# Gathering tokens with one fp32 product instead of three bf16 ones

## The chip, the cores and the metric

The kernel runs on one core of one Trainium2 chip. The metric is the device time of one execution in microseconds (us), the median of several runs. Before the change it is 1235.89 us (median of 3 runs, 1235.59 to 1236.54).

## What the kernel computes

One hybrid decoder layer on 256 tokens of width 1024, in fp32: a normalised input goes through a state-space branch and a convolution branch, both are gated and merged, projected by `w_out` and added back. Then comes a mixture of experts, which is the larger part of the time:

```python
hf = rmsnorm(h, norm_ffn_g)                      # 272 tokens, 16 of them dropped at the end
logits = hf @ router_w + router_b                # 32 experts
top_val, top_idx = lax.top_k(logits, 4)          # 4 experts for each token
probs = softmax(top_val)
for e in range(32):
    gu = hf @ w_gate_up[e] + b_gate_up[e]        # (T, 2048)
    g, lin = min(gu[:, :1024], 7), clip(gu[:, 1024:], -7, 7)
    act = g * sigmoid(1.702 * g) * (lin + 1)
    out += combine[:, e:e+1] * (act @ w_down[e] + b_down[e])
return rmsnorm(h + out, norm_final_g)
```

The weights of one expert are 12.6 MB; all 32 are read from HBM once.

## The kernel before, in words

The time falls into three stages.

The **mixer** (the first 230 us) ends with the product by `w_out` (line L1380), done for the first 128 tokens (c = 0) and then for the second 128 (c = 1).

The **routing** (about 230 to 264 us) adds the residual (L1007), transposes the tokens for the router (`residual_cols`, L1355), forms the logits (L1364), squares the tokens for the norm (ScalarE, L678), and on VectorE makes the normalised tokens `hf` (L1019, two instructions for each c), then the top 4 (`choose`, L1028 to L1043) with many small instructions in a row, each of which waits for the one before it. TensorE counts the tokens of each expert (L1495 to L1499), VectorE turns the counts into slots (`posm`, `cur`) and writes the one-hot matrix of the first block (`onehot_for`, L1060). TensorE then starts the first block: the biases (`bias`, L1451), the gather (L1405), and, once ScalarE has copied the gathered columns to `xT` (L694), the gate-up products (L1431), with the plan of the other blocks between them (L1511 to L1529).

The **blocks** (from 246 us): every block takes up to 64 token slots of one expert. There are 35 blocks here: 32 experts, some with more than 64 tokens. In a block TensorE does the gate-up products (64 of them, L1431, in four pairs of rows of the weights), the `middle`, and the down products (32, L1442). The middle holds, in this order on TensorE: the scatter of the block before (L1414), the first half of the gather for the next block, a wait for VectorE's activation (L1129 to L1136), transposes of the activation (L1464) and of the selection (L1468), the second half of the gather, a wait for ScalarE's copy of the transposed activation (`actT_ready`, L702), and then a branch on the parity of the expert to one of two copies of `down`.

The gather forms, for each of 8 groups of 128 features, `tokens^T x onehot`: 128 tokens by 128 features as the weights of TensorE, 64 columns of the one-hot matrix as the moving operand, summed over the two halves of the tokens (c) in PSUM. Before the change the fp32 tokens are held as three bf16 parts whose sum they are, `hp[:, 0..2]`, and so each of the 16 products is done three times. The parts are made once, in the routing: ScalarE casts (L683), GpSimd subtracts (L550), ScalarE casts the rest (L686), GpSimd subtracts again (L554), each in halves of 512 features, for c = 0 and for c = 1. ScalarE's exponentials for the routing weights (L688) come behind its casts.

All weights are loaded by DMAs that SyncE issues in one order. `first_dn(1, 1)` (L365), half of expert 1's down weights, goes to memory that `hf` and the rests `hr` occupy, so it waits for the last of the parts (`parts`). After it SyncE waits for `plan` and `plan_sel` (the plan of the blocks), and then issues each expert's loads as the buffers come free (L442 for gate-up, L448 for down).

Of the kernel before, what the change touches and what calls it, by code (L numbers as in the profile page):

```python
# [23 lines left out]
BF16 = mybir.dt.bfloat16  # L24
I32 = mybir.dt.int32
ALU = mybir.AluOpType
ACT = mybir.ActivationFunctionType
AX_X = mybir.AxisListType.X

P = 128  # L30
D = 1024
KT = D // P
S = 256
ST = S // P
# [10 lines left out]
BS = 64  # L45
# [25 lines left out]
def build(nc, T, out):  # L71
    with ExitStack() as ctx:
# [3 lines left out]
        def sem(name):  # L76
            return ctx.enter_context(nc.semaphore(name))
# [8 lines left out]
        rY, rG, rB, rA = (ring, Y_AT), (ring, G_AT), (ring, B_AT), (ring, A_AT)  # L86
        rC = sb("rC", [P, 4096])
        rD = sb("rD", [P, 3 * QB * L])
        rE = sb("rE", [P, 2 * QB * L])
# [7 lines left out]
        def view(r, at, *dims, rows=P, dt=F32):  # L97
            n = 1
            for d in dims:
                n *= d  # L100
            words = n // 2 if dt == BF16 else n
            if isinstance(r, tuple):
                r, at = r[0], r[1] + at
            v = r[0:rows, at:at + words]
            if dt != F32:
                v = v.bitcast(dt)
            if len(dims) == 2:
                v = v.rearrange("p (a b) -> p a b", b=dims[1])
            if len(dims) == 3:
                v = v.rearrange("p (a b c) -> p a b c", b=dims[1], c=dims[2])  # L110
            if len(dims) == 4:
                v = v.rearrange("p (a b c d) -> p a b c d", b=dims[1], c=dims[2], d=dims[3])
            return v
# [44 lines left out]
        h2 = view(rX, 0, ST, D)  # L158
        gffn = view(rF, 0, D)
        gfin = view(ring, KT * SLOT, D)  # L160
# [2 lines left out]
        bgu = view(rA, 0, 2 * D, rows=96)  # L163
        bg2 = view(rA, 2048, 2 * D, rows=96, dt=BF16)
        bp = view(rW, 0, 2 * D, rows=96, dt=BF16)
        hf = view(rA, 0, ST, D)
        hr = view(rA, 2048, ST, D)
        h2T = view(rD, 0, KT, S)
        hp = view(rC, 0, 3, ST, D, dt=BF16)
        g1 = view(rD, 0, 512)  # L170
        l1 = view(rD, 512, 512)
        sg = view(rD, 1024, 512)
# [5 lines left out]
        slots = view(rE, 1880, 2, BS)  # L178
        blks = view(rE, 2008, NBC)
        tri = view(rE, 2056, EXP, rows=EXP)  # L180
        onehot = view(rE, 0, ST, BS, dt=BF16)
        wsel = view(rE, 64, ST, P)
        selT = view(rE, 320, S)
        ebias = view(rE, 832, 2, P, dt=BF16)
# [42 lines left out]
        ss = sb("ss", [P, 16])  # L227
# [5 lines left out]
        ps = ctx.enter_context(nc.psum_tensor("ps", [P, 8, 512], F32))  # L233
# [11 lines left out]
        sumsq, ms_ready, root, rbc_mm = sem("sumsq"), sem("ms_ready"), sem("root"), sem("rbc_mm")  # L245
# [8 lines left out]
                                                  sem("var_mm"))  # L254
        var_ready, ln_root, ln_ready, conv_act = sem("var_ready"), sem("ln_root"), sem("ln_ready"), sem("conv_act")
        merge_ready, h2_ready, hf_ready = sem("merge_ready"), sem("h2_ready"), sem("hf_ready")
        h2T_act, h2T_dve, part1, rest1, part2, parts = (sem("h2T_act"), sem("h2T_dve"), sem("part1"), sem("rest1"),
                                                        sem("part2"), sem("parts"))
        logit_mm, top1, exps, masks, count_mm, pos_ready = (sem("logit_mm"), sem("top1"), sem("exps"), sem("masks"),
                                                            sem("count_mm"), sem("pos_ready"))  # L260
        plan_tr, plan_cols, plan_mm, plan_sel, plan = (sem("plan_tr"), sem("plan_cols"), sem("plan_mm"),
# [8 lines left out]
        stored, bq_zero, bgu_in, rw_in, bias_parts = (sem("stored"), sem("bq_zero"), sem("bgu_in"), sem("rw_in"),  # L270
                                                      sem("bias_parts"))
        result = [sem(f"result{n}") for n in range(ST)]
# [79 lines left out]
        def _(sp):  # L352
# [29 lines left out]
            for a in range(TG):  # L382
                h = min(SH, TAPS - SH * a)
# [39 lines left out]

            sp.wait_ge(wo_mm, 2 * ST)
            first_dn(1, 0)
            sp.wait_ge(parts, 2 * ST)
            first_dn(1, 1)

            sp.wait_ge(plan, 1)
# [44 lines left out]
        def _(pool):  # L474
            n = [0]
# [66 lines left out]

            nc.gpsimd.memset(selT, 0.0).then_inc(late_consts, 1)
            nc.gpsimd.memset(ysb, 0.0).then_inc(y_ready, 1)

            for c in range(ST):
                for a in range(2):
                    pool.wait_ge(part1, 2 * c + a + 1)
                    at = slice(512 * a, 512 * a + 512)
                    nc.gpsimd.tensor_tensor(hr[:, c, at], hf[:, c, at], hp[:, 0, c, at], ALU.subtract).then_inc(rest1, 1)  # L550
                for a in range(2):
                    pool.wait_ge(part2, 2 * c + a + 1)
                    at = slice(512 * a, 512 * a + 512)
                    nc.gpsimd.tensor_tensor(hp[:, 2, c, at], hr[:, c, at], hp[:, 1, c, at], ALU.subtract).then_inc(parts, 1)  # L554

        @block.scalar
        def _(act):
            n = [0]  # L560
# [13 lines left out]
            for c in range(2):  # L574
                act.wait_ge(x_in[c], 16)
                ins = nc.scalar.activation(junk, xin[:, c, :], ACT.Square, accum_out=ss[:, c:c + 1])
# [96 lines left out]
            for c in range(ST):  # L673
                act.wait_ge(h2_tr, 2 * c + 1)
                nc.scalar.copy(h2T[:, 0:4, c * P:(c + 1) * P], ps[:, 2 * c, :].rearrange("p (k t) -> p k t", t=P)
                               ).then_inc(h2T_act, 1)
                act.wait_ge(h2_ready, 2 * c + 2)
                nc.scalar.activation(hr[:, c, :], h2[:, c, :], ACT.Square, accum_out=ss[:, c:c + 1]).then_inc(sumsq, 1)  # L678
                act.wait_ge(ms_ready, 2 + c)
                nc.scalar.activation(ss[:, 9 + c:10 + c], ss[:, 6 + c:7 + c], ACT.Sqrt).then_inc(root, 1)  # L680
                for a in range(2):
                    act.wait_ge(hf_ready, 2 * c + a + 1)
                    nc.scalar.copy(hp[:, 0, c, 512 * a:512 * a + 512], hf[:, c, 512 * a:512 * a + 512]).then_inc(part1, 1)  # L683
                for a in range(2):
                    act.wait_ge(rest1, 2 * c + a + 1)
                    nc.scalar.copy(hp[:, 1, c, 512 * a:512 * a + 512], hr[:, c, 512 * a:512 * a + 512]).then_inc(part2, 1)  # L686
                act.wait_ge(top1, c + 1)
                nc.scalar.activation(ex[:, c, :], lg[:, c, :], ACT.Exp, bias=rs1[:, c:c + 1]).then_inc(exps, 1)  # L688
                if c == 0:
                    link(nc.scalar.activation(ss[:, 15:16], ss[:, 14:15], ACT.Sqrt))  # L690
# [25 lines left out]
            link(nc.scalar.activation(ss[:, 15:16], ss[:, 14:15], ACT.Sqrt))  # L716
            for c in range(ST):
                act.wait_ge(scattered, 2 * c + 2)
                nc.scalar.activation(hf[:, c, :], ps[:, 4 + 2 * c:6 + 2 * c, :].rearrange("p h n -> p (h n)"), ACT.Square,
                                     accum_out=ss[:, c:c + 1]).then_inc(sumsq, 1)  # L720
            act.wait_ge(ms_ready, 4)
            nc.scalar.activation(ss[:, 9:11], ss[:, 6:8], ACT.Sqrt).then_inc(root, 1)
            act.wait_ge(final_scale, 1)
            nc.scalar.activation(h2[:, 0, :], hr[:, 0, :], ACT.Copy, scale=ss[:, 12:13]).then_inc(result[0], 1)

        @block.vector
        def _(dve):
            n = [0]
# [59 lines left out]
            for c in range(2):  # L788
                ins = nc.vector.tensor_tensor(arow[:, c, :].rearrange("b (g p) -> b g p", g=2),
                                              arow[:, 2 + c, :].rearrange("b (g p) -> b g p", g=2),  # L790
                                              dts.unsqueeze(2).to_broadcast([NB, 2, 64]), ALU.mult)
# [20 lines left out]
            TT = nc.vector.tensor_tensor  # L812
# [336 lines left out]

            dve.wait_ge(sumsq, 4)  # L1150
            dve.wait_ge(fin_in, 16)
            TT(hr[:, 0, :], ps[:, 4:6, :].rearrange("p h n -> p (h n)"), gfin, ALU.mult)
            dve.wait_ge(sumsq, 5)
            nc.vector.tensor_scalar(ss[:, 6:8], ss[:, 0:2], 1.0 / D, EPS_RMS, ALU.mult, ALU.add).then_inc(ms_ready, 1)
            TT(hr[:, 1, 0:512], ps[:, 6, :], gfin[:, 0:512], ALU.mult)
            dve.wait_ge(root, 4)
            dve.wait_ge(ms_ready, 4)
            rsqrt(0, 2)
            nc.vector.engine_nop().then_inc(final_scale, 1)
            nc.vector.scalar_tensor_tensor(h2[:, 1, 512:], ps[:, 7, :], ss[:, 13:14], gfin[:, 512:], ALU.mult, ALU.mult)  # L1160
            nc.vector.tensor_scalar(h2[:, 1, 0:512], hr[:, 1, 0:512], ss[:, 13:14], None, ALU.mult).then_inc(result[1], 1)

        @block.tensor
        def _(pe):
            pe.wait_ge(consts, 7)
            for c, rows, at in ((0, P, META), (1, P, META + P), (2, META, 0)):
                pe.wait_ge(x_in[c], 16)
                for k in range(KT):
                    ins = nc.tensor.transpose(ps[:, k, at:at + rows], xin[0:rows, c, k * P:(k + 1) * P],
                                              ident[0:rows, 0:rows])  # L1170
# [4 lines left out]
            for c in range(4):  # L1175
                ins = nc.tensor.transpose(ps[:, 6, L + NB * c:L + NB * c + NB], arow[:, c, :], ident[0:NB, 0:NB])
            ins.then_inc(disc_tr, 1)
            pe.wait_ge(scales, 3)
            for c, rows, b, at in ((2, META, 0, 0), (0, P, 0, META), (1, P, 1, 0)):
                ins = nc.tensor.matmul(ps[:, b, L + at:L + at + rows], ones[0:rows, :], diag[0:rows, c, 0:rows],  # L1180
                                       start=True, stop=True)
# [218 lines left out]
            def gather(first, until):  # L1400

                for k in range(first, until):
                    for c in range(ST):
                        for part in range(3):
                            ins = nc.tensor.matmul(ps[:, 3, k * BS:(k + 1) * BS], hp[:, part, c, k * P:(k + 1) * P],  # L1405
                                                   onehot[:, c, :], start=(c == 0 and part == 0),
                                                   stop=(c == 1 and part == 2))
                return ins

            def scatter(last=False):  # L1410
# [90 lines left out]

            pe.wait_ge(onehot_ready, 1)
            bias()
            pe.wait_ge(parts, 2 * ST - 1)
            gather(0, KT // 2)
            pe.wait_ge(parts, 2 * ST)
            gather(KT // 2, KT).then_inc(gather_mm, 1)

            pe.wait_ge(blocks_ready, 1)
# [60 lines left out]
```

## Time and profile before the change

| | us |
|---|---|
| median of 3 runs | 1235.89 |
| the profiled execution, its own time | 1235.55 |
| span of that execution, first to last instruction | 1233.8 |
| TensorE busy in it | 1140.0 |
| VectorE / ScalarE / GpSimd busy | 333.5 / 188.7 / 44.5 |

The span is 1.75 us shorter than the execution's own time; what lies around it is not in the trace. In the rows below, times count from the first instruction. PE is a TensorE matmul, PEld its weight load, DVE VectorE, ACT ScalarE, POOL GpSimd, SP SyncE; L1405 is line 1405 of the kernel. PEclk is the granted clock of TensorE as a share of 2.4 GHz: 1.00 is 2.4 GHz, 0.50 is 1.2 GHz.

### The profile page before, as it was taken

The numbers are of one execution on the slowest core, as the hardware profiler recorded it, in microseconds if no ns is written. First come the engines' busy times: TensorE is split into PE (matmuls) and PEld (weight loads), VectorE is DVE, ScalarE is ACT, GpSimd is POOL, SyncE is SP. The second block draws the span as 40 slices with busy tenths as digits, with TensorE's granted clock in tenths as the row PEclk, the third lists the DMA queues.
The fourth block names the chain that finished last, engine by engine and source line by source line (L and its number), as shares of the span: only waits on it lengthen the run. The fifth ranks groups of instructions, "written<-read, shape, count | busy, mean of one in ns | idle before, by whom it ended". The sixth has DMA issues, their size and how long they took to land.

```text
span 1233.8 us, 17729 instructions
## 1 busy us (share of the span) xinstructions
PE 1140.0 (92%) x7148; PEld 530.0 (43%) x7149; DVE 333.5 (27%) x756; ACT 188.7 (15%) x279; POOL 44.5 (4%) x45
## 2 busy tenths in 40 slices
PE   6999999899999998989999999888888999999896
PEld 5877886433333433333334333333333334333332
DVE  7899153631112111111112111111111122111112
ACT  1311230401111111111111111111111111110002
POOL 1002050300000000000000000000000000000000
PEclk8999999899999999999999999999999999999998
DMA  9562562848699999999799999999999799999992
GB/s 266 166 183 93 186 243 103 330 195 367 271 429 430 427 431 426 429 430 399 287 429 429 428 429 428 428 429 429 429 427 428 302 382 430 428 430 428 428 429 89
DMA packets 57398, 436.42 MB, mean 354 GB/s; under 512 B 11056, under 2 KB 27504, under 8 KB 32704
## 3 DMA queue, kind: packets, MB, share of 16 engines
q1 hardware_dynamic: 57248, 436.03, 85.7%
q8 instruction: 16, 0.26, 0.1%
q10 hardware_dynamic: 128, 0.08, 0.0%
q14 instruction: 6, 0.05, 0.0%
HBM read 432.72 MB, written 1.05 MB: 352 GB/s over the span
## 4 chain that ended last, share of the span: by engine, by line
PE 55%; DMA 35%; DVE 8%; issue 1%; ACT 1%; ACTq 0%; SPq 0%; DVEq 0%
DMA ring<-in_w_gate_up 35%; PE ps L1431 25%; PE ps L1442 10%; PE ps L1196 7%; PE ps L1332 2%; PE ps L1380 2%; DVE rD L1136 2%; PE ps L1405 1%; PE ps L1282 1%; PE ps L1344 1%; DVE rD L1133 1%; DVE rD L1129 1%; PE ps L1464 1%; DVE rD L1130 1%; PE ps L1451 1%
## 5 line engine op out<-in xcount | busy, mean ns | idle before, releaser
L1431 PE MATMUL ps<-ring,rD 128*64 128x512 f32 x1664 | 372.7, 597 | 40.1 <-DMA ring<-in_w_gate_up 39.7
L1442 PE MATMUL ps<-ring,rD 128*64 128x512 f32 x1120 | 248.1, 595 | 4.5 <-issue 4.5
L1431 PEld LDWEIGHTS ps<-ring,rD 128*64 128x64 f32 x1664 | 118.2, 137 | 280.7 <-issue 202.3
L1129 DVE TENSOR_SCALAR rD<-ps 128x512 f32<-128x512 f32 x35 | 24.2, 692 | 438.1 <-PE ps L1431 438.1
L1442 PEld LDWEIGHTS ps<-ring,rD 128*64 128x64 f32 x1120 | 80.0, 137 | 145.5 <-issue 144.0
L1196 PE MATMUL ps<-ring 128*128 128x256 f32 (+1 forms) x448 | 103.9, 392 | 1.7 <-DVE ring L809 1.7
L700 ACT ACTIVATE rD<-rD 128x512 f32<-128x512 f32 x35 | 22.0, 630 | 509.0 <-DVE rD L1129 509.0
L1196 PEld LDWEIGHTS ps<-ring 128*128 128x128 f32 x448 | 85.6, 193 | 17.7 <-issue 3.4
L1055 DVE CAST rE<-rE 128x64 bf16 (+1 forms) x36 | 7.0, 196 | 298.2 <-PE ps L1431 297.9
L1414 PE MATMUL ps<-rD,rE 64*128 64x512 f32 x288 | 71.5, 615 | 0.7 <-ACT rD L706 0.7
L1405 PEld LDWEIGHTS ps<-rE,rC 128*128 128x128 bf16 x1728 | 58.3, 99 | 27.7 <-issue 27.3
L1431 PE MATMUL ps<-early,rD 128*64 128x512 f32 x288 | 65.3, 595 | 1.0 <-DMA early<-in_w_gate_up 0.2
L1431 PE MATMUL ps<-late,rD 128*64 128x512 f32 x288 | 65.0, 592 | 0.0
L1405 PE MATMUL ps<-rE,rC 128*128 128x64 bf16 x1728 | 63.5, 195 | 0.0
L706 ACT COPY rD<-ps 128x512 f32<-128x512 f32 x35 | 20.5, 585 | 231.8 <-PE ps L1442 231.8
L1414 PEld LDWEIGHTS ps<-rD,rE 64*128 64x128 f32 x288 | 24.8, 186 | 46.9 <-issue 45.4
L700 ACT ACT_TABLE_LOAD x32 | 41.1, 1283 | 8.2 <-DVEq L1092 7.7
L1464 PE MATMUL ps<-ident,rD 128*128 128x128 f32 x140 | 23.0, 287 | 19.1 <-DVE rD L1136 19.1
L1431 PEld LDWEIGHTS ps<-early,rD 128*64 128x64 f32 x288 | 20.5, 137 | 43.9 <-issue 36.7
L1136 DVE TENSOR_TENSOR rD<-rD 128x512 f32<-128x512 f32 x35 | 36.7, 1047 | 1.2
L1431 PEld LDWEIGHTS ps<-late,rD 128*64 128x64 f32 x288 | 21.3, 136 | 33.4 <-issue 30.4
L702 ACT COPY rD<-ps 128x512 f32<-128x512 f32 x35 | 20.5, 585 | 89.7 <-PE ps L1464 89.7
(328 smaller groups left out, 698.4 us busy)
## 6 DMA issues: line engine op xcount, KB each, us to landing
ring<-in_w_gate_up SPq DMA_DIRECT2D x96, 2048.0 KB, 24.3
ring<-in_w_down SPq DMA_DIRECT2D x64, 2048.0 KB, 20.3
late<-in_w_gate_up SPq DMA_DIRECT2D x16, 2048.0 KB, 26.1
early<-in_w_gate_up SPq DMA_DIRECT2D x16, 2048.0 KB, 30.5
ring<-in_w_in SPq DMA_DIRECT2D x14, 1024.0 KB, 6.6
ring<-in_w_out SPq DMA_DIRECT2D x4, 1024.0 KB, 6.2
ring<-late SPq DMA_DIRECT2D x16, 142.0 KB, 3.2
ring<-in_w_s_lin SPq DMA_DIRECT2D x2, 1024.0 KB, 5.7
```

The lines of the kernel that those rows point to most:

```text
L700: nc.scalar.activation(sg, g1, ACT.Sigmoid, scale=ALPHA).then_inc(sg_ready, 1)
L702: nc.scalar.copy(actT, ps[:, 0, :].rearrange("p (j s) -> p j s", s=P)).then_inc(actT_ready, 1)
L1129: nc.vector.tensor_scalar(g1, ps[:, 0, :], LIMIT, None, ALU.min).then_inc(g1_ready, 1)
L1136: nc.vector.tensor_tensor(g1.rearrange("p (j n) -> p n j", j=4), l1.rearrange("p (n j) -> p n j", j=4), sg.rearrange("p (n j) -> p n j", j ...
L1196: ins = nc.tensor.matmul(ps[:, z % 2, 0:L - n0], w[:, k, (z % 2) * P:(z % 2) * P + P], hT[:, k, n0:L], start=(k == 0), stop=(k == KT - 1))
L1332: ins = nc.tensor.matmul(ps[:, bank(use), g * S:(g + 1) * S], w[:, k, (n % 4) * P:(n % 4) * P + P], ya[:, k, :], start=(k == 0), stop=(k = ...
L1380: ins = nc.tensor.matmul(ps[:, 4 + 2 * c + h, :], merged[:, k, c * P:(c + 1) * P], w[:, k % 2, 512 * h:512 * h + 512], start=(k == 0), sto ...
L1405: ins = nc.tensor.matmul(ps[:, 3, k * BS:(k + 1) * BS], hp[:, part, c, k * P:(k + 1) * P], onehot[:, c, :], start=(c == 0 and part == 0), ...
L1414: ins = nc.tensor.matmul(ps[:, 4 + 2 * c + h, :], selT[64 * h:64 * h + 64, c * P:(c + 1) * P], ysb[64 * h:64 * h + 64, :], start=False, st ...
L1431: ins = nc.tensor.matmul(ps[64 * h:64 * h + 64, a, :], xT[:, k, :], gsl[odd][n][:, at:at + 512], start=False, stop=(k == KT - 1), skip_gro ...
L1442: ins = nc.tensor.matmul(ps[64 * h:64 * h + 64, 2, :], actT[:, k % 4, 64 * (k // 4):64 * (k // 4) + 64], dsl[odd][k // 4][:, at:at + 512], ...
L1464: ins = nc.tensor.transpose(ps[:, 0, j * P:(j + 1) * P], g1[:, j * P:(j + 1) * P], ident[:, :])
```

## The change

The gather reads the fp32 tokens `hf` directly, with a one-hot matrix in fp32. The three parts, the instructions that make them and their semaphores go. `hf` moves to the memory that held the parts, the scratch output of the squares beside it, and the last stage's scaled rows get a name of their own. The load `first_dn(1, 1)` waits for `bias_parts` (the last use of the memory it overwrites) instead of the parts, and TensorE's first gather waits for `hf_ready`.

```diff
-        hf = view(rA, 0, ST, D)
-        hr = view(rA, 2048, ST, D)
+        hf = view(rC, 0, ST, D)
+        squares = view(rC, 2 * D, ST, D)
+        scaled = view(rA, 2048, ST, D)
-        hp = view(rC, 0, 3, ST, D, dt=BF16)
...
-        onehot = view(rE, 0, ST, BS, dt=BF16)
+        onehot = view(rE, 576, ST, BS)
...
             first_dn(1, 0)
-            sp.wait_ge(parts, 2 * ST)
+            sp.wait_ge(bias_parts, 1)
             first_dn(1, 1)
...
-            for c in range(ST):
-                for a in range(2):
-                    pool.wait_ge(part1, 2 * c + a + 1)
-                    at = slice(512 * a, 512 * a + 512)
-                    nc.gpsimd.tensor_tensor(hr[:, c, at], hf[:, c, at], hp[:, 0, c, at], ALU.subtract).then_inc(rest1, 1)
-                for a in range(2):
-                    pool.wait_ge(part2, 2 * c + a + 1)
-                    at = slice(512 * a, 512 * a + 512)
-                    nc.gpsimd.tensor_tensor(hp[:, 2, c, at], hr[:, c, at], hp[:, 1, c, at], ALU.subtract).then_inc(parts, 1)
...
-                nc.scalar.activation(hr[:, c, :], h2[:, c, :], ACT.Square, accum_out=ss[:, c:c + 1]).then_inc(sumsq, 1)
+                nc.scalar.activation(squares[:, c, :], h2[:, c, :], ACT.Square, accum_out=ss[:, c:c + 1]).then_inc(sumsq, 1)
...
-                for a in range(2):
-                    act.wait_ge(hf_ready, 2 * c + a + 1)
-                    nc.scalar.copy(hp[:, 0, c, 512 * a:512 * a + 512], hf[:, c, 512 * a:512 * a + 512]).then_inc(part1, 1)
-                for a in range(2):
-                    act.wait_ge(rest1, 2 * c + a + 1)
-                    nc.scalar.copy(hp[:, 1, c, 512 * a:512 * a + 512], hr[:, c, 512 * a:512 * a + 512]).then_inc(part2, 1)
...
                 for k in range(first, until):
                     for c in range(ST):
-                        for part in range(3):
-                            ins = nc.tensor.matmul(ps[:, 3, k * BS:(k + 1) * BS], hp[:, part, c, k * P:(k + 1) * P],
-                                                   onehot[:, c, :], start=(c == 0 and part == 0),
-                                                   stop=(c == 1 and part == 2))
+                        ins = nc.tensor.matmul(ps[:, 3, k * BS:(k + 1) * BS], hf[:, c, k * P:(k + 1) * P],
+                                               onehot[:, c, :], start=(c == 0), stop=(c == 1))
...
             bias()
-            pe.wait_ge(parts, 2 * ST - 1)
+            pe.wait_ge(hf_ready, 2 * ST - 1)
             gather(0, KT // 2)
-            pe.wait_ge(parts, 2 * ST)
+            pe.wait_ge(hf_ready, 2 * ST)
             gather(KT // 2, KT).then_inc(gather_mm, 1)
```

In the last stage the rows that were written to `hf` and `hr` go to `squares` and `scaled`, with the same instructions.

## Rows read from the trace of the kernel before

**Rows 1.** The page: busy time by engine; a group with count, busy, mean ns, idle before.
```profile
PE 1140.0 (92%) x7148; PEld 530.0 (43%) x7149; DVE 333.5 (27%) x756; ACT 188.7 (15%) x279; POOL 44.5 (4%) x45
...
L1464 PE MATMUL ps<-ident,rD 128*128 128x128 f32 x140 | 23.0, 287 | 19.1 <-DVE rD L1136 19.1
```

**Rows 2.** Windows: length, busy PE, PEld, DVE, ACT, POOL, then PEclk, DMA share, GB/s.
```profile
315.00:580.00 265.00, 246.64 (x1566) 95.82 (x1564) 46.96 (x107) 34.82 (x48) 0.00 (x0) 1.00 0.99 421
585.00:593.00 8.00, 8.00 (x40) 2.80 (x38) 0.00 (x0) 0.00 (x0) 0.00 (x0) 1.00 0.00 0
...
249.00:263.00 14.00, 14.00 (x66) 5.38 (x62) 3.49 (x13) 1.28 (x1) 0.00 (x0) 0.95 0.00 0
```

**Rows 3.** The chain that ended last, 220 to 256: start, length, engine, tile, line, count.
```profile
220.93 1.71 PE ps L1364 x16
...
241.91 1.06 PE ps L1451 x3
242.98 2.69 PE ps L1405 x48
246.32 5.62 PE ps L1431 x16
252.51 3.58 PE ps L1431 x16
```

**Rows 4.** Timeline 236 to 240, GpSimd and VectorE: start, length, engine, line, shapes.
```profile
236.10 0.58 DVE L1033 TENSOR_TENSOR rE<-rE 128x32 f32<-128x32 f32 x1
236.60 1.20 POOL L550 TENSOR_TENSOR ring<-ring,rC 128x512 f32<-128x512 f32 x1
236.61 0.18 DVE L1034 TENSOR_TENSOR rE<-rE 128x32 f32<-128x32 f32 x1
236.92 0.96 DVE L1036 TENSOR_TENSOR_SCAN rE<-ones,rE 128x32 f32<-128x32 f32 x1
237.76 1.15 POOL L554 TENSOR_TENSOR rC<-ring,rC 128x512 bf16<-128x512 f32 x1
238.10 0.86 DVE L1039 SCALAR_TENSOR_TENSOR rE<-rE 128x32 f32<-128x32 f32 x1
238.88 1.15 POOL L554 TENSOR_TENSOR rC<-ring,rC 128x512 bf16<-128x512 f32 x1
239.00 1.08 DVE L1041 TENSOR_TENSOR rE<-rE 128x32 f32<-128x32 f32 x1
```

**Rows 5.** Lines by form: count, busy us, mean ns, idle before.
```profile
L918 DVE TENSOR_TENSOR_SCAN early<-sp_,early 128x136 f32<-128x136 f32 x8 | 2.8, 420 | 0.0
...
L1229 PE MATMUL ps<-rW,ring 128*128 128x128 f32 x32 | 3.8, 278 | 0.0
```

**Rows 6.** Windows around the routing, columns as in Rows 2.
```profile
229.90:233.20 3.30, 2.27 (x20) 1.82 (x17) 1.91 (x8) 1.84 (x4) 0.00 (x0) 1.00 0.97 412
233.30:236.60 3.30, 3.30 (x9) 1.97 (x9) 3.19 (x7) 1.24 (x2) 1.32 (x2) 0.50 1.08 462
236.70:240.00 3.30, 0.64 (x2) 0.00 (x0) 3.16 (x6) 2.72 (x4) 3.30 (x3) 1.00 0.96 377
240.20:250.20 10.00, 8.32 (x71) 4.50 (x73) 2.15 (x15) 0.58 (x1) 0.00 (x0) 0.50 0.76 321
```

**Rows 7.** Timeline of the middle of an even expert's block, 348 to 350.
```profile
348.63 0.66 PE L1464 MATMUL ps<-ident,rD 128*128 128x128 f32 x4 [0.54 <-DVE rD L1136]
...
349.32 0.58 ACT L702 COPY rD<-ps 128x512 f32<-128x512 f32 x1 [2.56 <-PE ps L1464]
...
350.18 0.65 PE L1442 MATMUL ps<-ring,rD 128*64 128x512 f32 x2
```

**Rows 8.** The chain in an odd expert's block: second half of the gather, then biases.
```profile
323.16 0.70 PE ps L1405 x24
323.86 0.24 issue
...
331.19 0.43 PE ps L1451 x4
```

More of the change, by code:

```diff
@@ L256, in build @@
         merge_ready, h2_ready, hf_ready = sem("merge_ready"), sem("h2_ready"), sem("hf_ready")
-        h2T_act, h2T_dve, part1, rest1, part2, parts = (sem("h2T_act"), sem("h2T_dve"), sem("part1"), sem("rest1"),
-                                                        sem("part2"), sem("parts"))
+        h2T_act, h2T_dve = sem("h2T_act"), sem("h2T_dve")
         logit_mm, top1, exps, masks, count_mm, pos_ready = (sem("logit_mm"), sem("top1"), sem("exps"), sem("masks"),
@@ L718, in _ @@
                 act.wait_ge(scattered, 2 * c + 2)
-                nc.scalar.activation(hf[:, c, :], ps[:, 4 + 2 * c:6 + 2 * c, :].rearrange("p h n -> p (h n)"), ACT.Square,
+                nc.scalar.activation(squares[:, c, :], ps[:, 4 + 2 * c:6 + 2 * c, :].rearrange("p h n -> p (h n)"), ACT.Square,
                                      accum_out=ss[:, c:c + 1]).then_inc(sumsq, 1)
@@ L723, in _ @@
             act.wait_ge(final_scale, 1)
-            nc.scalar.activation(h2[:, 0, :], hr[:, 0, :], ACT.Copy, scale=ss[:, 12:13]).then_inc(result[0], 1)
+            nc.scalar.activation(h2[:, 0, :], scaled[:, 0, :], ACT.Copy, scale=ss[:, 12:13]).then_inc(result[0], 1)
         @block.vector
@@ L1151, in _ @@
             dve.wait_ge(fin_in, 16)
-            TT(hr[:, 0, :], ps[:, 4:6, :].rearrange("p h n -> p (h n)"), gfin, ALU.mult)
+            TT(scaled[:, 0, :], ps[:, 4:6, :].rearrange("p h n -> p (h n)"), gfin, ALU.mult)
             dve.wait_ge(sumsq, 5)
             nc.vector.tensor_scalar(ss[:, 6:8], ss[:, 0:2], 1.0 / D, EPS_RMS, ALU.mult, ALU.add).then_inc(ms_ready, 1)
-            TT(hr[:, 1, 0:512], ps[:, 6, :], gfin[:, 0:512], ALU.mult)
+            TT(scaled[:, 1, 0:512], ps[:, 6, :], gfin[:, 0:512], ALU.mult)
             dve.wait_ge(root, 4)
@@ L1160, in _ @@
             nc.vector.scalar_tensor_tensor(h2[:, 1, 512:], ps[:, 7, :], ss[:, 13:14], gfin[:, 512:], ALU.mult, ALU.mult)
-            nc.vector.tensor_scalar(h2[:, 1, 0:512], hr[:, 1, 0:512], ss[:, 13:14], None, ALU.mult).then_inc(result[1], 1)
+            nc.vector.tensor_scalar(h2[:, 1, 0:512], scaled[:, 1, 0:512], ss[:, 13:14], None, ALU.mult).then_inc(result[1], 1)
         @block.tensor
```

## The prediction, on record before the result

> **What bounds the kernel now.** I read the page first: TensorE is busy 92% of the span [rows 1], so the eye goes to TensorE, but the windows say that most of the span belongs to the DMA queues. From 315 to 580 us they run at 421 GB/s with a share of 0.99 while TensorE has idle time [rows 2]. Between such stretches lie places where the DMAs stand still: 249 to 263 (the plan of the blocks is not there yet), and 585 to 593 (buffers full) [rows 2]; there are a few more like the second. Hence the path: TensorE and the routing until the loads of expert 1 go out at about 263, one or two blocks more of TensorE until the queues run full, then the queues, with a block or two of TensorE at each standstill and at the end. By the chain and these windows I count about 8 block middles that set the end, of 35. What is won before 263 moves everything behind it; what is won or lost in a block's middle counts about 8 times.
>
> The chain then shows the routing: small VectorE instructions until 240, the biases 241.91, the first gather 242.98, gate-up from 246.32 [rows 3]. The timeline of the same stretch shows why it is slow: three of VectorE's instructions on 128x32 elements take 0.96, 0.86 and 1.08 us, and each ends 50 to 80 ns after a GpSimd subtraction does (237.88 after 237.80; 238.96 after 238.91; 240.08 after 240.03). A fourth, 0.58 us, ends 0.08 us after the next subtraction has started; L1034, of the same kind as it, took 0.18 us [rows 4]. So VectorE stands behind GpSimd's subtractions, which are the ones that the change takes out.
>
> **The change part by part.**
>
> *The subtractions go.* Without them I take L1033 and L1041 at 0.18 us, as L1034 [rows 4]. The scan L1036 lies between 0.18 and 0.35 us (eight scans of 136 columns in 2.8 us [rows 5]), and L1039 between 0.18 and 0.30; I take 0.22 for both, near the small end because 32 columns are nearer to L1034. Saved: 0.40 + 0.74 + 0.64 + 0.90 = 2.68 us (2.5 to 2.8). It is all on the path: each waits for the one before it, and TensorE, done with its earlier work 0.64 us after 236.70 [rows 6], waits for the counts. With 2.65 us the biases start at 239.26. The same saving for the first 128 tokens is hidden by TensorE's projection. ScalarE's casts and GpSimd's own time hide nothing and block nothing else on the path.
>
> *The first gather.* Before: 48 bf16 products in 2.69 us, 56 ns each, at half clock; in a block at full clock 24 take 0.70, 29 ns each [rows 3, 8]. After: 16 fp32 products with 128x128 weights and 64 columns, a form that the trace lacks. With 32 columns 16 take 1.71 us, 107 ns each [rows 3]; with 128 columns 32 are busy 3.8 us, 119 ns each with their tail [rows 5]. Both ends are close, so the weight load sets the pace and 64 columns cost about 110 ns, 215 ns at half clock. Below it can't be under 107; above, if load and columns did not overlap (a 128-column form costs no more than 119, so columns alone are at most 60 for 64), 170 ns. Cost of the first gather: 16 x 0.215 = 3.44 us at half clock, +0.75; 1.76 at full clock.
>
> *The clock.* It was high at 236.70 to 240.00, with TensorE nearly idle, and low from 240.2 to 250.2 [rows 6]. If it falls when it did, at about 240.1, the biases run at full clock (0.43 us [rows 8] in place of 1.06), ending at 239.69; 0.4 us of the gather, 3.5 products, runs at full clock, 12.5 at 215 ns: end 242.8. The copy to `xT` puts 0.65 us between gather and gate-up (245.67 to 246.32 [rows 3]): gate-up at 243.4, 2.9 us earlier. If it falls before the biases: 239.26 + 1.06 + 3.44 + 0.65 = 244.4, 1.9 us earlier. I take the middle, 2.4. The clock came back 4 us after gate-up began; I assume the same distance. The first sixteen gate-up products took 5.62 us, a later sixteen 3.58 [rows 3], so up to 2 us are open here, and about 1 us the other way.
>
> *The gather in the blocks.* The first half is 8 x 0.11 = 0.88 us where 0.70 was, in front of a wait for VectorE of 19.1 / 35 = 0.55 us [rows 1]: hidden. The second half decides more. In an even expert's block the down products started 1.55 us after the transposes (348.63 to 350.18), 0.28 after ScalarE's copy (end 349.90) [rows 7]; The gather's 0.70 us [rows 8] began by 349.48 at the latest; 0.88 us from there end at 350.36, 0.18 late, and less if it was done before the copy and its first weight load runs under the transposes. So 0 to 0.2 us. In an odd one 0.24 us lay between gather and down already [rows 8]: nothing. Were load and columns not overlapped, 8 x 0.17 = 1.36 us: +0.5 and +0.4 us. I take 0.05 in every second one of 8: +0.2, and, since the DMA queue takes back part of a late block, +0.1.
>
> *The rest.* `first_dn(1, 1)` goes out some 9 us earlier. The queues are full until 248 (shares 0.97, 1.08, 0.96 [rows 6]), it stands behind the same loads, and its data are first needed by block 1's down products near 298: nothing; SyncE's next instruction waits for the plan either way. The fp32 one-hot costs VectorE at most a few hundredths of a microsecond once; in the blocks VectorE waits for TensorE there. The moved scratch buffers change no instruction.
>
> Sum: 2.4 - 0.1 = 2.3 us off the profiled execution, 1235.55 to 1233.25; the median lies 0.34 above that execution, so 1233.6.
>
> **The rivals.**
>
> *The clock stays high.* The change closes most of TensorE's idle time between 237.3 and 240.4. Then biases 0.43, gather 1.76, copy 0.65: gate-up at 242.1, 4.2 us earlier, and its first sixteen products cost 3.6 in place of 5.6: 6.2 us off, 1229.7. For it: that idle time lies just before the fall. Against it: the clock also fell at 233.2 after a stretch in which TensorE was busy for 2.27 of 3.30 us [rows 6], and the new stretch, with its small products and a gather that waits for weight loads, is thinner than that one. The Trainium skill's page "TensorE: Matmul & The Clock Gate", section "HAM oscillation — how this bites in real kernels", ties the fall to gaps in which TensorE waits; by that rule this rival is the forecast, and the trace agrees with it at 240.1 but not at 233.2. Chance 0.15.
>
> *The gather gives it back.* If load and columns add up (170 ns), the eight middles cost up to 4 x 0.5 + 4 x 0.4 = 3.6 us and the first gather 1 us more; the queues take back half, and about 0 is left: 1235.5. For it: no row has this form; against it: the 32- and 128-column forms agree. Chance 0.15.
>
> *Slower: the clock falls inside the blocks.* Where 24 products kept the array's columns busy (29 ns for 64 columns), the fp32 ones leave it half empty behind the weight loads, twice in a middle, beside 0.55 us of waiting. A stretch at half clock as at 233.3 to 236.6 costs half of its 3.3 us, 1.7 us [rows 6]. If it hits all 8 middles on the path: +13.6 - 2.3 = +11, 1247. It decides from two of them on, and the kernel is measurably slower from three. Against it: the clock is 1.00 over all of 315 to 580, with waits for DMA in it [rows 2]. Chance 0.08.
>
> **How the numbers follow.** The forecast's own case has 0.62, from 1 us less to 3.4 us less (1232.4 to 1234.9). About 0.2% of the time, 2.5 us, is what a measurement of this kernel tells from no change. Of the 0.62, 0.27 lies beyond 2.5 us saved, since the two falls of the clock give 1.8 and 2.8 and the stretch behind them is open; with the high clock's 0.15 that makes 0.42 faster. The same: 0.35 of the forecast and 0.13 of the gather that gives it back, 0.48. Slower: 0.08 and 0.02 of the costs unseen, 0.10. The range 1229.4 to 1236.8 takes in the high clock at one end and the gather that gives it back, with 1 us of cost on top, at the other; outside lies the clock falling in the blocks.
>
> **What would show it.** L1036, L1039 and L1041 of the second half near 0.2 us, and the counts' products at about 237.8; if they stay near 1 us, the reason was not GpSimd. Sixteen L1405 in 1.7 to 3.5 us, and starts 107 to 115 ns apart at full clock in the blocks; 170 would be the second rival. The clock's low stretch from about 240 to about 247 (forecast), absent (first rival), or low shares behind 300 us (third). The distance from transposes to down products 1.55 to 1.75 us in even blocks, 1.8 in odd ones. The plan's loads at about 260 in place of 263; if they go out there and the end doesn't move as much, the path through the DMA queues was read wrongly.

## The result and the profile after

The changed kernel takes 1248.88 us (median of 4 runs, 1248.75 to 1248.96) against 1236.22 before (median of 4): a ratio of 1.0103, 95% interval 1.0085 to 1.012. It is 12.7 us slower; the forecast was 2.3 us faster, and the time lies outside the range. The profiled execution took 1248.83 us, with a span of 1247.1 (1233.8 before).

The page after (busy time and share by engine; then the group of the gather with count, busy, mean ns, idle before):

```profile
PE 1206.7 (97%) x6572; PEld 603.1 (48%) x6573; DVE 329.2 (26%) x756; ACT 183.7 (15%) x271; POOL 35.0 (3%) x37
...
L1385 PE MATMUL ps<-rE,rC 128*128 128x64 f32 x1152 | 143.4, 279 | 0.0
```

The group of the gather on the page before was:

```profile
L1405 PE MATMUL ps<-rE,rC 128*128 128x64 bf16 x1728 | 63.5, 195 | 0.0
```

1728 records are 36 gathers of 48. The changed source has 16 products in a gather, which would be 576; the trace has 1152, 36 times 32. Each fp32 product is issued as two matmuls. The same holds for the counts of gate-up and down products given for the kernel before: 64 and 32 are matmuls of a block, for 32 and 16 products in the source. Below, a number of fp32 matmuls is always one of the trace. The group of the gather is busy 80 us longer.

Where that lands is in the chain that ended last. After, in the routing and in one block (start, length, engine, tile, line, count):

```profile
240.42 7.04 PE ps L1385 x32
248.12 6.26 PE ps L1410 x16
254.95 3.58 PE ps L1410 x16
...
323.93 1.92 PE ps L1393 x8
325.85 1.93 PE ps L1385 x16
328.44 1.73 PE ps L1385 x16
330.17 7.02 PE ps L1421 x32
```

The first three lines are the gather, the first sixteen gate-up matmuls and the second sixteen. Against [rows 3] the gather starts 2.56 us earlier (240.42 for 242.98), but takes 7.04 us in place of 2.69, so that gate-up starts 1.8 us later (248.12 for 246.32) and its second sixteen 2.44 later (254.95 for 252.51). The other four are the middle of a block, from the scatter of the block before to the down products. The chain holds no VectorE line there any more: TensorE works without a gap, and both halves of the gather are on it.

The starts of the down products of the third, thirteenth, twenty-seventh and last block, before:

```profile
324.11 7.09 PE ps L1442 x32
...
600.48 7.06 PE ps L1442 x32
...
994.63 7.09 PE ps L1442 x32
...
1213.49 7.11 PE ps L1442 x32
```

and after:

```profile
330.17 7.02 PE ps L1421 x32
...
609.06 7.02 PE ps L1421 x32
...
1005.55 7.02 PE ps L1421 x32
...
1226.82 7.04 PE ps L1421 x32
```

The lag is 6.1, 8.6, 10.9 and 13.3 us. 2.4 of it is there before the first block's middle, 3.6 come in the first three blocks, and 2.5, 2.3 and 2.4 more by the thirteenth, the twenty-seventh and the last, which follow the two standstills of the DMAs and the last stretch of the queues. In between the lag does not stand still. It grows where TensorE sets the pace (10.8 us at the seventh block, 13.4 at the seventeenth), and then the DMA queues, running without a pause, take the surplus back (6.9 at the eleventh, 9.8 at the twenty-sixth). What is left in the end, 13.3 - 2.4 = 10.9 us, is that of about nine middles, each longer by about 1.2 us. The nine comes from this division; it is not a list of nine blocks.

The middle after, TensorE and ScalarE's copy of the transposed activation, in the timeline:

```profile
327.61 0.61 PE L1443 MATMUL ps<-ident,rD 128*128 128x128 f32 x4
...
328.25 0.58 ACT L683 COPY rD<-ps 128x512 f32<-128x512 f32 x1 [2.92 <-PE ps L1443]
328.27 1.90 PE L1385 MATMUL ps<-rE,rC 128*128 128x64 f32 x16
330.10 0.65 PE L1421 MATMUL ps<-ring,rD 128*64 128x512 f32 x2
```

Transposes to down products: 2.49 us, where an even block had 1.55 [rows 7] and an odd one 1.8. ScalarE's copy no longer decides: it ends at 328.83, 1.27 us ahead of the down products. The gather does, which they follow at once. Sixteen matmuls in 1.73 us on the chain are 108 ns each, close to the 110 that the prediction used, at twice the number.

VectorE did what was expected of it. Timeline after, the instructions of [rows 4] without GpSimd beside them:

```profile
236.03 0.18 DVE L1014 TENSOR_TENSOR rE<-rE 128x32 f32<-128x32 f32 x1
...
236.45 0.21 DVE L1017 TENSOR_TENSOR_SCAN rE<-ones,rE 128x32 f32<-128x32 f32 x1
...
236.89 0.25 DVE L1020 SCALAR_TENSOR_TENSOR rE<-rE 128x32 f32<-128x32 f32 x1
237.18 0.19 DVE L1022 TENSOR_TENSOR rE<-rE 128x32 f32<-128x32 f32 x1
```

0.58, 0.96, 0.86 and 1.08 us became 0.18, 0.21, 0.25 and 0.19: 2.65 us off, as priced. And the clock after (windows: length, busy PE, PEld, DVE, ACT, POOL, then PEclk, DMA share, GB/s):

```profile
236.70:240.00 3.30, 2.21 (x11) 0.60 (x9) 2.06 (x13) 0.00 (x0) 0.00 (x0) 0.50 1.05 427
240.20:250.20 10.00, 9.65 (x44) 7.88 (x44) 0.77 (x5) 0.58 (x1) 0.00 (x0) 0.50 0.74 315
250.40:253.20 2.80, 2.80 (x8) 0.71 (x6) 0.00 (x0) 0.00 (x0) 0.00 (x0) 0.50 0.00 0
253.60:255.60 2.00, 2.00 (x12) 0.86 (x10) 0.53 (x3) 0.00 (x0) 0.00 (x0) 1.00 0.00 0
...
270.00:600.00 330.00, 326.48 (x1738) 142.25 (x1736) 56.22 (x131) 43.85 (x60) 0.00 (x0) 1.00 0.92 390
```

It is low until 253.4, 3 us later than before, and 1.00 through the blocks. From 236.7 to 240, where the kernel before had 1.00 [rows 6], it is low as well.

### The profile page after: what moved, and what is told of

Its sections match the earlier page's. It is cut to its first block, busy times and chain, and to the rows that moved or that the text cites. A ratio compares the mean times of both kernels' runs of the same rounds, so it can differ in the third digit from the quotient of the medians.

```text
span 1247.1 us, 16561 instructions
## 1 busy us (share of the span) xinstructions
PE 1206.7 (97%) x6572; PEld 603.1 (48%) x6573; DVE 329.2 (26%) x756; ACT 183.7 (15%) x271; POOL 35.0 (3%) x37
## 4 chain that ended last, share of the span: by engine, by line
PE 73%; DMA 23%; DVE 3%; issue 1%; ACT 0%; ACTq 0%; SPq 0%; DVEq 0%
PE ps L1410 30%; DMA ring<-in_w_gate_up 22%; PE ps L1421 14%; PE ps L1385 8%; PE ps L1177 7%; PE ps L1393 4%; PE ps L1313 2%; PE ps L1361 2%; PE ps L1263 1%; PE ps L1325 1%; PE ps L1430 1%; PE ps L1443 1%; DMA ring<-in_ssm_a_im 0%; PE ps L1378 0%; PE ps L1447 0%
## 5 line engine op out<-in xcount | busy, mean ns | idle before, releaser
L1410 PEld LDWEIGHTS ps<-ring,rD 128*64 128x64 f32 x1664 | 117.9, 137 | 252.6 <-issue 216.1
L1385 PEld LDWEIGHTS ps<-rE,rC 128*128 128x128 f32 x1152 | 137.3, 196 | 27.3 <-issue 27.3
L1421 PEld LDWEIGHTS ps<-ring,rD 128*64 128x64 f32 x1120 | 77.2, 137 | 142.4 <-issue 140.0
L1385 PE MATMUL ps<-rE,rC 128*128 128x64 f32 x1152 | 143.4, 279 | 0.0
L1110 DVE TENSOR_SCALAR rD<-ps 128x512 f32<-128x512 f32 x35 | 24.2, 692 | 406.4 <-PE ps L1410 406.4
L1361 PE MATMUL ps<-ring 128*128 128x512 f32 x64 | 28.0, 593 | 0.0
```

The source lines that it names most:

```text
L1110: nc.vector.tensor_scalar(g1, ps[:, 0, :], LIMIT, None, ALU.min).then_inc(g1_ready, 1)
L1361: ins = nc.tensor.matmul(ps[:, 4 + 2 * c + h, :], merged[:, k, c * P:(c + 1) * P], w[:, k % 2, 512 * h:512 * h + 512], start=(k == 0), sto ...
L1385: ins = nc.tensor.matmul(ps[:, 3, k * BS:(k + 1) * BS], hf[:, c, k * P:(k + 1) * P], onehot[:, c, :], start=(c == 0), stop=(c == 1))
L1410: ins = nc.tensor.matmul(ps[64 * h:64 * h + 64, a, :], xT[:, k, :], gsl[odd][n][:, at:at + 512], start=False, stop=(k == KT - 1), skip_gro ...
L1421: ins = nc.tensor.matmul(ps[64 * h:64 * h + 64, 2, :], actT[:, k % 4, 64 * (k // 4):64 * (k // 4) + 64], dsl[odd][k // 4][:, at:at + 512], ...
```

## The experiments

Times are medians; a ratio is against the kernel before, run on the same chip beside it (1235.88 us with the first three, 1236.53 with the last four). A start in a profile is compared with care: by the chains, the product by `w_out`, ahead of which all these kernels are alike, begins between 199.39 us (the changed kernel; 199.46 before) and 201.50 (e4).

**e1: the subtractions gone, the gather as before.** The kernel before without GpSimd's subtractions and ScalarE's second casts; what waited for them (the gather, `first_dn(1, 1)`) waits for the first casts. The diff is shortened.

```diff
-                nc.gpsimd.tensor_tensor(hr..., hf..., hp[:, 0, c, at], ALU.subtract)   # and the second one
...
-                nc.scalar.copy(hp[:, 1, c, ...], hr[:, c, ...])
...
-    matmul(..., hp[:, part, c, k * P:(k + 1) * P], onehot[:, c, :], ...)
+    matmul(..., hp[:, 0, c, k * P:(k + 1) * P], onehot[:, c, :], ...)                  # three times
```

> The kernel before, with GpSimd's subtractions and ScalarE's casts of the rests left out; the gather still does its 48 bf16 products, all of them on the first part (the two smaller parts are left out of the sum). Theory (the loss is the fp32 products; the lock of VectorE behind GpSimd was real): the scan and the two instructions behind it take about 0.2 us each, the first gate-up starts 2.5 to 2.9 us earlier than before, blocks stay at 26.07 and 26.35 us, and the time is 1233.0 to 1234.5 against about 1236.2 before. Rival (what was won on VectorE is given back by a longer low stretch of TensorE's clock, and that is what the change lost): within 1 us of before, or slower.

Measured: 1232.68 us, ratio 0.9976 (0.9967 to 0.9986). The chain of its profiled execution:

```profile
240.61 2.69 PE ps L1391 x48
243.32 0.59 ACT rD L680
243.96 3.65 PE ps L1417 x16
```

and two windows:

```profile
233.30:243.20 9.90, 8.81 (x68) 5.50 (x67) 5.49 (x23) 2.84 (x4) 0.00 (x0) 0.50 1.02 430
243.60:253.00 9.40, 9.04 (x39) 3.31 (x40) 2.75 (x15) 1.59 (x2) 0.00 (x0) 1.00 0.46 195
```

Gate-up starts 2.4 us earlier than before [rows 3], just short of the 2.5 to 2.9 expected, and the time is 0.3 us below its range. In this execution the clock came back at about 243.4, ahead of gate-up, whose first sixteen matmuls took 3.65 us; the range had not reckoned with that. The execution itself took 1230.97, and the ten times lie between 1230.49 and 1234.55. So the first half of the change, alone, is worth about 3 us, in the profiled execution with the help of the early clock. The rival, no gain or a loss, falls: without the fp32 products nothing is given back.

**e2: half of the fp32 products.** The changed kernel, the gather over c = 0 alone.

```diff
-                    for c in range(ST):
+                    for c in range(1):
```

> The changed kernel with the gather over the first 128 tokens alone (the second half of the tokens is left out of the sum): 8 fp32 products in each gather in place of 16. Theory (each fp32 product is issued as two matmuls of 112 ns, so that the 16 that I priced were 32): 16 matmul records in each gather, which is the number that the prediction priced, transposes to down products 1.55 to 1.75 us, blocks of 26.1 to 26.4 us, and a time of 1232.5 to 1235.5. Rival (the fp32 form or the clock costs the time, not the count): low clock until about 254 and a time above 1240.

Measured: 1234.1 us, ratio 0.9983 (0.9974 to 0.9993). It has 576 matmuls for 288 products in the gather, and in one block of its chain:

```profile
294.69 0.84 PE ps L1385 x8
295.53 0.22 issue
295.75 7.09 PE ps L1421 x32
```

The gather's half is 0.84 us for 8 matmuls, and a pause of 0.22 us is back between it and the down products. In an even expert's block the timeline has the transposes and the down products at

```profile
346.61 0.66 PE L1443 MATMUL ps<-ident,rD 128*128 128x128 f32 x4 [0.31 <-DVE rD L1117]
...
348.26 2.80 PE L1421 MATMUL ps<-ring,rD 128*64 128x512 f32 x12
```

1.65 us apart, where the kernel before had 1.55 [rows 7]; an odd one (320.28 to 322.09 in the chain) has 1.81, as before. The clock is back before 248.5, not at 254:

```profile
248.50:253.00 4.50, 4.50 (x24) 1.72 (x22) 1.98 (x10) 1.28 (x1) 0.00 (x0) 1.00 0.00 0
```

This is the kernel that the prediction priced, with the number of matmuls that it assumed; its forecast was 1233.6. The rival, that the fp32 form or the clock costs the time whatever the count, falls.

**e3: whole first gather, half the products in the blocks.**

```diff
+            def gather(first, until, halves=1):
+                    for c in range(halves):                      # the first gather passes 2
```

> The changed kernel with the first gather whole and the gathers inside the blocks over the first 128 tokens alone (the rest left out of the sum). It parts the loss in the routing from the loss in the blocks. Theory: about 2.4 us of the loss against before stays (first gather of 32 matmuls, clock low until about 254) and the blocks' 9 x 1.2 us go: 1237 to 1239.5. Rival (the routing and its clock hold most of the loss): 1244 or more.

Measured: 1237.93 us, ratio 1.0015 (1.0006 to 1.0025). Against the kernel before beside it 2.1 us stay: the routing with its 32 matmuls at half clock (7.03 us in the chain). The other 10.6 of the 12.7 us lost go with half of the products in the blocks.

**e4: two bf16 parts.** The third part is dropped, GpSimd writes the second as bf16 at once (ScalarE's second casts go), and holds the subtractions for c = 1 until VectorE is through with the top 4. The diff is shortened.

```diff
...
+                if c:
+                    pool.wait_ge(masks, 2)
+                    nc.gpsimd.tensor_tensor(hp[:, 1, c, at], hf[:, c, at], hp[:, 0, c, at], ALU.subtract).then_inc(parts, 1)
...
-                        for part in range(3):
+                        for part in range(2):
```

> A version that may beat both: the kernel before with two bf16 parts in place of three (the third, some 2^-17 of a token, is dropped), one subtraction for each half on GpSimd written as bf16 at once, and for the second 128 tokens these subtractions wait until VectorE is through with the top 4. Theory: VectorE's scan and the two instructions behind it near 0.2 us, the first gather 32 bf16 products of 56 ns at half clock (1.8 us), gate-up 3 to 3.5 us earlier than before, blocks unchanged at 26.07 and 26.35 us because ScalarE's copy sets the down products: 1231.5 to 1233.5 against about 1235.9. Rival (held subtractions come too late and the gather waits for them, or two parts shorten the blocks): 1234 or more, or below 1229.

Measured: 1233.39 us, ratio 0.9975 (0.9966 to 0.9985). The time is in the range, its reason only in part. Timeline of its routing (in brackets the idle time before, and what ended it):

```profile
238.55 0.21 DVE L1029 TENSOR_TENSOR_SCAN rE<-ones,rE 128x32 f32<-128x32 f32 x1
...
239.76 2.27 POOL L552 TENSOR_TENSOR rC<-ring,rC 128x512 bf16<-128x512 f32 x2 [13.11 <-DVE rE L1035]
...
240.98 1.26 DVE L1053 TENSOR_SCALAR rE<-rE 128x64 bf16<-128x64 f32 x2
```

The scan is short, but the one-hot matrix, which took 0.4 us before, now takes 1.26 and is done 0.2 us after the held subtractions end: the stall has moved to it. I had taken that instruction, with one input, to be free of it. That the subtractions hold it is read from this overlap alone; no run parts the two.

In this execution, the slowest of the ten (1234.84 us), gate-up starts at 245.86, only 0.46 us earlier than in [rows 3]. But its product by `w_out` began 2.04 us later than the one before. Counted from there, gate-up is 2.5 us earlier where 3 to 3.5 were expected, and what is missing is about the 0.84 us of the stall.

The blocks are unchanged, as expected. A half of the gather has 16 matmuls now in place of 24, and the down products of an even block still wait, here by name, for ScalarE's copy:

```profile
349.60 2.79 PE L1435 MATMUL ps<-ring,rD 128*64 128x512 f32 x12 [0.21 <-ACT rD L695]
```

They start 1.55 us after the transposes (348.05). The same 1.55 with a shorter gather says that before the change, too, they stood behind ScalarE's copy and not behind the gather.

**e5: e4, with TensorE kept busy.** The residual products of c = 0, which overwrite the same result, are repeated in places where TensorE waits.

```diff
...
             residual_cols(1)
+            residual(0)
             logits(1)
+            residual(0)
...
+            residual(0, 1)
             pe.wait_ge(onehot_ready, 1)
             bias()
```

> The kernel of e4 with TensorE's residual products for the first 128 tokens repeated (they overwrite the same result): once ahead of the second logits, once more behind them, and half of one ahead of the first biases, in places where TensorE waits. Theory (the clock falls because TensorE is thinly used in the routing): the clock stays at or comes back to full before the first gather; gather about 0.9 us, first sixteen gate-up products 3.6 in place of 5.6: 1228.5 to 1230.5. Rival (the fall does not hang on that work): the time of e4, or up to 1 us more for the added products.

Measured: 1230.62 us, ratio 0.9953 (0.9937 to 0.997), 0.1 us above the range. It is 5.9 us below the kernel before, and 18.3 below the changed kernel, whose median comes from runs of its own. All four times (1229.57 to 1231.27) lie below all ten of e4 (1231.9 to 1234.84). The clock stayed high in the routing:

```profile
233.30:236.60 3.30, 3.30 (x21) 2.50 (x20) 2.69 (x9) 0.90 (x4) 0.00 (x0) 1.00 1.00 427
240.20:250.20 10.00, 8.53 (x72) 3.54 (x72) 4.16 (x19) 0.89 (x2) 1.43 (x2) 1.00 0.93 392
```

and the chain has the short gather and the short gate-up behind it (1.83 and 5.72 us in e4):

```profile
242.52 1.05 PE ps L1400 x32
244.24 3.65 PE ps L1426 x16
```

**e6: the kernel before, with TensorE kept busy.** The same products and one pair more, nothing else.

```diff
+            residual(0)                   # ahead of logits(1), behind it, and once more ahead of the counts
+            residual(0, 1)                # ahead of the first biases
```

> The kernel before with the same repeated products and one pair more (VectorE is slower there, so TensorE waits longer). It prices the low clock in the routing by itself. Theory: biases, first gather and first gate-up at full clock: 3 to 4 us off, 1232 to 1233. Rival: no change, within 1 us of 1235.9.

Measured: 1232.22 us, ratio 0.9969 (0.9959 to 0.9979). PEclk is 1.00 from 240.2 to 250.2, where [rows 6] have 0.50:

```profile
240.20:250.20 10.00, 9.17 (x89) 4.38 (x91) 3.23 (x20) 0.59 (x2) 0.00 (x0) 1.00 0.77 324
```

and the first gather takes 1.52 us for its 48 products, the first gate-up 3.65:

```profile
242.62 1.52 PE ps L1407 x48
...
244.81 3.65 PE ps L1433 x16
```

All ten times (1231.3 to 1234.3) lie below all nineteen of the kernel before beside it (1234.72 to 1237.52). The low clock of the routing cost the kernel before about 4 us.

**e7: half of the columns.** The changed kernel with 32 columns of the one-hot matrix in each product.

```diff
-    matmul(ps[:, 3, k * BS:(k + 1) * BS], hf..., onehot[:, c, :], ...)
+    matmul(ps[:, 3, k * BS:k * BS + BS // 2], hf..., onehot[:, c, 0:BS // 2], ...)
```

> The changed kernel with 32 columns of the one-hot matrix in each gather product in place of 64 (the other half of the slots is left out). Theory (the weight load of 128x128 fp32 sets the pace): still 112 ns from one matmul to the next, blocks of 27.4 us, 1247 to 1250. Rival (the columns set it): about 56 ns, blocks near 26.3 us, 1236 to 1240.

Measured, in a single execution: 1247.11 us. The second half of the gather in a block of its chain:

```profile
299.65 1.71 PE ps L1385 x16
```

1.71 us for 16 matmuls of 32 columns, 1.73 for 16 of 64: between these two the columns do not matter, and blocks stay at 27.4 us. The rival falls. What is left as the pace is something that each matmul costs whatever its columns; the load of its 128x128 fp32 weights is the likely one, but it was not varied by itself.

## Why the prediction was wrong

The step that failed is "After: 16 fp32 products with 128x128 weights and 64 columns", and the division behind it: "With 32 columns 16 take 1.71 us". The row counts matmuls of the trace, not products of the source. L1364 is a loop over 8 groups of features, 8 products, and its row says x16; the other anchor, L1229, has 16 products and x32; the down products are 16 in the source and x32 in the chain. So 1.71 us was the price of 8 products, and the two anchors agreed because both were halved. I divided by the count of the row and multiplied by the count of the source. For bf16 the two are the same (48 products, x48), which hid it.

Point by point:

- *VectorE behind GpSimd*: right, in place and size (2.65 us).
- *The first gather*: priced at +0.75 us at half clock, measured +4.35 (7.04 for 2.69). With 32 x 0.215 the working gives 6.9, so that the price of one matmul and the half clock were right.
- *The clock*: expected high until about 240, low to 247. It was low from 233 to 253.4 without a break; of the two falls priced, the one ahead of the biases came nearest (they took 1.06 us, 239.36 to 240.42). Gate-up, behind which it comes back, began 4.2 us later than forecast (248.12 for 243.9), and the clock came back 5.3 us behind its start where 4 were assumed. The first sixteen gate-up matmuls took 6.26 us, inside the bounds given.
- *The blocks*: priced at 0 to 0.2 us for each second half, hidden for each first. With 32 matmuls the second half is 1.73 on the chain, and the down products start 0.7 to 0.9 us later after the transposes; the first half, 1.93, is longer than the 0.70 and the 0.55 of waiting together, and adds 0.4 to the distance from scatter to transposes (3.34 us before, 3.75 after, from the two timelines). That is 1.1 to 1.35 a block: 27.43 in place of 26.35 and 26.07. With the assumed number of matmuls the price holds: in e2 an even block's down products come 0.1 us later behind the transposes, an odd one's not at all.
- *The number of middles on the path*: about 8 in the prediction, about nine by the lag. This part of the reading held, and with it the time could have been had: -2.65 + 4.35 + 0.7 for the clock (6.26 for 5.62) + 9 x 1.2 = +13.2, where the two profiled spans differ by 13.3 and the medians by 12.7.
- *The rest*: nothing, as priced. The early `first_dn(1, 1)` moved no time that the trace shows.
- *The rivals*: "slower" named 1247 us, but by a fall of the clock in the blocks, which did not come (PEclk 1.00 from 270 to 600, and to 1230 too); that the number is near is luck. The one that was nearest in kind, the gather that gives it back, had the right place (the second halves, ScalarE's copy no longer the last) and a third of the price. No rival asked whether the count was right.
- *The high clock*, given 0.15, did not come. In the profiled execution of e1 it was back before gate-up, and it can be had on purpose (e5, e6). Why it returns early in one execution and late in another is open.

The count could have been questioned. The Trainium skill's page "FP8 and Floating Point Precision", section "TensorE Precision Notes", gives true fp32 four passes through the array. The trace agrees once matmuls are counted by product: a 512-column product by `w_out` is two matmuls of 429 ns at full clock (40 in 17.17 us for 20 products), which is four cycles of 2.4 GHz for each column. In the chain of the changed kernel, where the line is L1361:

```profile
199.39 17.17 PE ps L1361 x40
```

The Trainium skill's page "SBUF — State Buffer", section "SBUF: two separate sides", says that VectorE and GpSimd share a pair of ports, which one of them holds for a whole instruction. [rows 4] agree, with VectorE ending 50 to 80 ns after GpSimd.

## What to carry to other kernels

Before a row's mean or its share of a chain becomes the price of one operation, divide its count by the number of times the source issues that operation; here fp32 products count double, bf16 ones and fp32 transposes once (L1464: 140 for 4 in each of 35 blocks). Three bf16 products at 29 ns are cheaper than one fp32 product of two matmuls at 110 ns when the moving operand is narrow (64 columns here); the weight load is the likely reason. GpSimd's work beside a chain of small VectorE instructions can cost most of its length on the path (2.65 us beside three subtractions of 1.15 to 1.20) though neither engine is busy over all, and moving it can move the stall (e4). Two profiles are better compared from an instruction that both have than from the span's start: in e4 that changes 0.46 us into 2.5.

## What the runs showed of the hardware

At full clock an fp32 matmul with 128x128 weights takes 107 ns with 32 columns (16 in 1.71 us, e7) and 108 with 64 (16 in 1.73, the changed kernel), a bf16 one of 64 columns 29 (24 in 0.70 [rows 8]).

A one-input VectorE instruction can apparently stand behind GpSimd too: the two that write the one-hot matrix took 0.4 us before, and 1.26 in e4 beside two subtractions.

The clock can be held by work that changes no result: with five (e5) or seven (e6) more fp32 products of 512 columns in the routing, ten or fourteen matmuls, it stayed at 1.00 where it had been 0.50 for 10 us, worth about 3 us on top of e4 and about 4 on the kernel before.

In e3 the clock fell once inside the blocks, towards the end of a wait of 2.69 us (1144.56 to 1147.25) for a load of gate-up weights:

```profile
1143.00:1146.60 3.60, 1.56 (x8) 0.29 (x4) 0.00 (x0) 0.00 (x0) 0.00 (x0) 1.00 1.02 428
1146.90:1150.20 3.30, 2.95 (x8) 1.00 (x10) 0.00 (x0) 0.00 (x0) 0.00 (x0) 0.50 1.02 432
```

It came while the DMA queues set the pace (share 1.02); no run shows what it cost.

Executions drift apart before the routing. In e4, whose product by `w_out` began 2.04 us later than the kernel before's, PEclk was still 0.50 from 24.2 to 24.7 us, where the kernel before had 1.00 from 21.7. That the one makes the other is a guess.
